# Plain shift on the halo of the second h, u outputs masked in PSUM, and two modulation products ahead of the weight split

## The diff under test

The second h takes the plain shift on all its 258 columns: `h_hi` and `h_lo` are made with one operation each for a block, not two, and `halo_shift` and `halo_bias` are gone, with eight ScalarE operations that made the former. In their place ScalarE multiplies the first two columns of each u output from the fourth pair on by the mask, in PSUM, and VectorE waits for that ahead of its taps. In steps 32 and 33 VectorE reduces the step's modulation block before the step's weight split, not after it.

```diff
--- before.py
+++ after.py
@@ -165,6 +165,11 @@
     if j < 5 * NK:
         return TILES + 2 + (j - 2 * NK) * (U_UP + 1 - TILES - 2) // (3 * NK - 1)
     return U_UP + 12 + 4 * (j - 5 * NK)
+
+
+def blocks_at(s):
+
+    return [j for j in range(2 * NK, len(ADA_BLOCKS)) if ada_step(j) == s]
 
 
 def v_shift_step(i):
@@ -227,8 +232,6 @@
         ones = sb("ones", [P, P])
         mod_sum = sb("mod_sum", [P, 6 * NK])
         scale_bias = sb("scale_bias", [P, 2, NK])
-        halo_bias = sb("halo_bias", [P, NK])
-        halo_shift = sb("halo_shift", [P, NK])
         scale = sb("scale", [P, 2, NK])
         gate = sb("gate", [P, 2, NK])
         ps = ctx.enter_context(nc.psum_tensor("ps", [P, BANKS, 512], F32))
@@ -317,7 +320,7 @@
 
         v_hi_made, v_ready = sem("v_hi_made"), sem("v_ready")
         v_shift_hi_made, v_shift_ready = sem("v_shift_hi_made"), sem("v_shift_ready")
-        rescaled, u_shifted = sem("rescaled"), sem("u_shifted")
+        rescaled, u_shifted, u_masked = sem("rescaled"), sem("u_shifted"), sem("u_masked")
         u_tapped, u_tap1, convolved, silu_made = sem("u_tapped"), sem("u_tap1"), sem("convolved"), sem("silu_made")
         gated, mid_hi_made, mid_ready, out_made = sem("gated"), sem("mid_hi_made"), sem("mid_ready"), sem("out_made")
 
@@ -452,9 +455,6 @@
 
                 v = 3 * stage * NK + k
                 act.wait_ge(ada_done, shift_done(stage, k))
-                if stage == 1:
-                    act.activation(halo_shift[:, k:k + 1], mod_sum[:, v:v + 1], ACT.Identity, scale=cols[:, V_MASK:V_MASK + 1],
-                                   bias=halo_bias[:, k:k + 1])
                 act.activation(shift[:, stage, k:k + 1], mod_sum[:, v:v + 1], ACT.Identity,
                                bias=cols[:, V_ADA + v:V_ADA + v + 1]).then_inc(shift_made, 1)
 
@@ -477,8 +477,7 @@
             def make_h_hi(k):
                 act.wait_ge(shift_made, NK + k + 1)
                 act.wait_ge(scaled, k + 1)
-                act.activation(h_hi[:, k, HALO:2 * HALO], h[:, k % H_RING, 0:HALO], ACT.Identity, bias=halo_shift[:, k:k + 1])
-                act.activation(h_hi[:, k, 2 * HALO:N1], h[:, k % H_RING, HALO:N2], ACT.Identity, bias=shift[:, 1, k:k + 1]
+                act.activation(h_hi[:, k, HALO:N1], h[:, k % H_RING, 0:N2], ACT.Identity, bias=shift[:, 1, k:k + 1]
                                ).then_inc(h_hi_made, 1)
 
             def copy_c(k):
@@ -521,6 +520,7 @@
                 else:
                     act.wait_ge(chunk_done, up_chunk(2 * f))
                     u = ps[:, 2 * f % BANKS, :]
+                    act.activation(u[:, 0:HALO], u[:, 0:HALO], ACT.Copy, scale=cols[:, V_MASK:V_MASK + 1]).then_inc(u_masked, 1)
                 if f >= Z_RING:
                     act.wait_ge(mid_ready, f - Z_RING + 1)
                 tap = V_FC + 2 * NF + f
@@ -539,7 +539,7 @@
             act.wait_ge(c_spread, 1)
             act.activation(cond[:].rearrange("p (b n) -> p b n", b=2), ps[:, 0:2, :], ACT.Silu).then_inc(cond_made, 1)
             split(0)
-            act.wait_ge(bias_made, 1)
+            act.wait_ge(bias_made, 2)
             for k in range(NK):
                 make_scale(0, k)
                 if k > 0 and k not in RAW_UNITS:
@@ -615,6 +615,10 @@
                 dve.scalar_tensor_tensor(out=block_of, in0=block_of, scalar=1.0, in1=cond[:], op0=ALU.mult, op1=ALU.mult,
                                          accum_out=mod_sum[:, v * NK + k:v * NK + k + 1]).then_inc(ada_done, 1)
 
+            def add_blocks(s):
+                for j in blocks_at(s):
+                    add_up(j)
+
             def make_gate(which):
                 v = (2 + 3 * which) * NK
                 dve.wait_ge(ada_done, (GATE1_DONE, GATE2_DONE)[which])
@@ -665,11 +669,8 @@
 
                 dve.wait_ge(shift_made, NK + k + 1)
                 dve.wait_ge(h_hi_made, NK + k + 1)
-                for cut, by in ((slice(0, HALO), halo_shift[:, k:k + 1]), (slice(HALO, N2), shift[:, 1, k:k + 1])):
-                    to = slice(cut.start + HALO, cut.stop + HALO)
-                    op = dve.scalar_tensor_tensor(out=h_lo[:, k, to], in0=h[:, k % H_RING, cut], scalar=by,
-                                                  in1=h_hi[:, k, to].bitcast(F32), op0=ALU.add, op1=ALU.subtract)
-                op.then_inc(h_ready, 1)
+                dve.scalar_tensor_tensor(out=h_lo[:, k, HALO:N1], in0=h[:, k % H_RING, 0:N2], scalar=shift[:, 1, k:k + 1],
+                                         in1=h_hi[:, k, HALO:N1].bitcast(F32), op0=ALU.add, op1=ALU.subtract).then_inc(h_ready, 1)
 
             def split(n):
 
@@ -739,6 +740,8 @@
                     return cols[:, V_FC + i * NF + f:V_FC + i * NF + f + 1]
 
                 dve.wait_ge(u_tapped, f + 1)
+                if f >= V_PAIRS:
+                    dve.wait_ge(u_masked, f - V_PAIRS + 1)
                 dve.scalar_tensor_tensor(out=z(f), in0=u[:, 1:1 + OWN], scalar=tap(1), in1=z(f),
                                          op0=ALU.mult, op1=ALU.add).then_inc(u_tap1, 1)
                 dve.wait_ge(u_tap1, f + 1)
@@ -775,9 +778,7 @@
             for stage in range(2):
                 v, gain = V_ADA + (1 + 3 * stage) * NK, (V_GM, V_GF)[stage]
                 dve.scalar_tensor_tensor(out=scale_bias[:, stage, :], in0=cols[:, v:v + NK], scalar=1.0,
-                                         in1=cols[:, gain:gain + NK], op0=ALU.add, op1=ALU.mult)
-            v = V_ADA + 3 * NK
-            dve.tensor_scalar(halo_bias[:], cols[:, v:v + NK], cols[:, V_MASK:V_MASK + 1], None, ALU.mult).then_inc(bias_made, 1)
+                                         in1=cols[:, gain:gain + NK], op0=ALU.add, op1=ALU.mult).then_inc(bias_made, 1)
             dve.wait_ge(cond_made, 1)
             for k in range(NK):
                 add_up(2 * k)
@@ -828,6 +829,8 @@
                 for i in range(V_UNITS):
                     if v_shift_step(i) == s - 1:
                         make_v_shift_lo(i)
+                if s in (U_UP, U_UP + 1):
+                    add_blocks(s)
                 for n in splits_at(s)[1:] if s == TILES else splits_at(s - 1) if s > TILES + 1 else ():
                     split(n)
                 for k in range(2, NK):
@@ -848,13 +851,12 @@
                     if up_step(2 * f + 1) == s:
                         make_mid(f)
 
-                blocks = [j for j in range(2 * NK, len(ADA_BLOCKS)) if ada_step(j) == s]
-                for j in blocks:
-                    add_up(j)
+                if s not in (U_UP, U_UP + 1):
+                    add_blocks(s)
                 for d in range(NK):
                     if mixer_out_step(d) == s:
                         make_v_lo(d)
-                for j in blocks:
+                for j in blocks_at(s):
                     if j + 1 == GATE1_DONE:
                         make_gate(0)
                     if j + 1 == GATE2_DONE:
```

## The computation

```python
def rmsnorm(x, g):
    return x * lax.rsqrt(jnp.mean(x * x, axis=-1, keepdims=True) + RMS_EPS) * g

def conv_ffn(h, w_up, w_conv, w_down):
    u, g = jnp.split(h @ w_up, 2, axis=-1)
    return (jax.nn.silu(causal_dwconv(u, w_conv)) * g) @ w_down      # 3 taps

mod = silu(c) @ ada_w + ada_b                                        # 6 x 1024
sh1, sc1, gt1, sh2, sc2, gt2 = jnp.split(mod, 6, axis=-1)
h = rmsnorm(x, ln_mix_g) * (1.0 + sc1) + sh1
x = x + gt1 * short_conv_mixer(h, sc_in, sc_conv, sc_out)
h = rmsnorm(x, ln_ffn_g) * (1.0 + sc2) + sh2                         # the second h
x = x + gt2 * conv_ffn(h, ffn_up, ffn_conv, ffn_down)
```

## Baseline

| | us |
|---|---|
| median of 3 runs | 320.55 (320.29 to 321.08) |
| the profiled execution's own time | 322.13 |
| its span, slowest core (core 4) | 320.6 |
| spans of the eight cores | 318.8 to 320.6 |
| TensorE busy in the span | 302.1 (94%) |
| VectorE busy | 242.5 (76%) |
| ScalarE busy | 166.9 (52%) |

### Profiler output for the unedited kernel

One profiled execution on the slowest core, in us unless ns is written; L12 is line 12 of the kernel. 1 busy time (PEld: TensorE's weight loads), 2 busy tenths in 40 slices (PEclk: granted clock), 3 DMA queues, 4 the chain that ended last, 5 costly groups with the idle time before them and its releaser, 6 DMA issues.

```text
span 320.6 us, 7024 instructions; the slowest of 8 cores (318.8 to 320.6 us)
## 1 busy us (share of the span) xinstructions
PE 302.1 (94%) x2440; PEld 293.2 (91%) x2440; DVE 242.5 (76%) x410; ACT 166.9 (52%) x296; POOL 3.9 (1%) x10
## 2 busy tenths in 40 slices
PE   6887679999999999989999999999999999999996
PEld 3787668899999899989899999999999999999996
DVE  0689984889996999899779999977877774445510
ACT  2545545464435577767577766736465563333300
POOL 1200000000000000000000000000000000000000
PEclk9979999999999999999999999999999999999999
DMA  6999999999999999997638888976686677754000
GB/s 166 298 316 337 337 329 309 318 317 334 321 331 327 319 327 331 323 303 209 208 131 242 236 255 263 303 237 241 199 285 190 206 203 221 221 190 131 31 24 17
DMA packets 22645, 79.20 MB, mean 247 GB/s; under 512 B 2513, under 2 KB 3665, under 8 KB 22610
## 3 DMA queue, kind: packets, MB, share of 16 engines
q1 hardware_dynamic: 22610, 78.75, 77.3%
HBM read 77.69 MB, written 1.05 MB: 246 GB/s over the span
## 4 chain that ended last, share of the span: by engine, by line
PE 68%; DVE 10%; issue 8%; DMA 5%; ACT 5%; SPq 2%; DVEq 0%; ACTq 0%
PE ps L881 21%; PE ps L885 21%; PE ps L884 21%; PE ps L893 6%; DMA raw<-weights 5%; DVE ada L615 4%; DVE w_lo L677 3%; ACT w_hi L433 1%; SPq L378 1%; DVE h_lo L670 1%; DVE x L709 1%; ACT shift L458 1%; DVE h L660 1%; ACT sq L465 1%; ACT h_hi L470 1%
## 5 line engine op out<-in xcount | busy, mean ns | idle before, releaser
L881 PE MATMUL ps<-h_hi,w_hi 128*128 128x258 f32 (+2 forms) x448 | 126.8, 283 | 8.6 <-DVE h_lo L651 7.2
L885 PE MATMUL ps<-h_hi,w_lo 128*128 128x258 f32 (+2 forms) x448 | 125.5, 280 | 0.0
L884 PE MATMUL ps<-h_lo,w_hi 128*128 128x258 f32 (+2 forms) x448 | 125.1, 279 | 0.0
L433 ACT ACTIVATE w_hi<-raw 128x1024 fp32r<-128x1024 f32 x92 | 96.5, 1053 | 35.5 <-PE ps L881 25.3
L677 DVE TENSOR_TENSOR w_lo<-raw,w_hi 128x1024 fp32r<-128x1024 f32 x92 | 111.1, 1219 | 3.0 <-ACT w_hi L433 2.7
L881 PEld LDWEIGHTS ps<-h_hi,w_hi 128*128 128x128 f32 x448 | 84.4, 188 | 10.6 <-issue 10.5
L884 PEld LDWEIGHTS ps<-h_lo,w_hi 128*128 128x128 f32 x448 | 84.4, 188 | 0.1
L885 PEld LDWEIGHTS ps<-h_hi,w_lo 128*128 128x128 f32 x448 | 84.3, 188 | 0.0
L881 PE MATMUL ps<-mid_hi,w_hi 128*128 128x256 f32 (+2 forms) x288 | 80.9, 281 | 1.8 <-DVE mid_lo L721 1.0
L884 PE MATMUL ps<-mid_lo,w_hi 128*128 128x256 f32 (+2 forms) x288 | 80.0, 278 | 0.0
L885 PE MATMUL ps<-mid_hi,w_lo 128*128 128x256 f32 (+2 forms) x288 | 80.0, 278 | 0.0
(11 more groups left out here) (82 smaller groups left out, 208.4 us busy)
## 6 DMA issues: line engine op xcount, KB each, us to landing
raw<-weights SPq DMA_DIRECT2D x98, 512.0 KB, 6.4
ada<-ada_t SPq DMA_DIRECT2D x48, 512.0 KB, 15.2
x<-x_t SPq DMA_DIRECT2D x2, 520.0 KB, 5.5
out_t<-work SPq DMA_DIRECT2D x8, 128.0 KB, 3.3
cols_sb<-cols SPq DMA_DIRECT2D x1, 77.5 KB, 9.6
work<-c_row SPq DMA_DIRECT2D x1, 4.0 KB
```

The costliest lines, as they stand in the source:

```text
L433: act.activation(row_of(w_hi_rows, n), raw[:, n % RAW, :], ACT.Copy).then_inc(w_hi_made, 1)
L881: first = pe.matmul(out_cols, hi, v_hi, start=start, stop=False)
L884: pe.matmul(out_cols, hi, v_lo, start=False, stop=False)
L885: op = pe.matmul(out_cols, lo, v_hi, start=False, stop=stop)
```

## A guess before measuring

TensorE was taken to bound the kernel from the mixer's output on; closing three waits (1.0, 0.6, 0.6 us) gives 2.2 us at most, taken as 1.9 us: 320.55 - 1.9 = 318.6 us, range 317.8 to 320.2 us.

## On the chip

Run time went down by 0.71%.

The changed kernel takes 318.25 us (median; 317.99 to 318.91), the kernel before 320.56 us beside it. The ratio is 0.9929, with a 95% interval of 0.9915 to 0.9943: 2.3 us less, between 1.8 and 2.7.

What follows compares the result with a forecast made beforehand.

Steps and rivals of the forecast that it cites:

- the last split shift columns: V stage's fourth unit: TensorE waits 1.0 us; earlier modulation block and halo_shift's leaving ScalarE were to close it.
- the last squares: TensorE's 0.6 us wait, longer of two, nearly closes as columns VectorE awaited come up to 0.5 us earlier.
- the second h's low part: TensorE's 0.6 us wait for its last two blocks goes, with VectorE's eight small operations dropped and its earlier start.
- The three waits are 2.2 us together: On TensorE's path: shift columns 1.0 us, last squares 0.6 us, second h's low part 0.6 us; 2.2 us at most.
- Two terms: TensorE's waits for the split shift columns, 1.0 us, and for the second h's low part, 0.6 us.
- The third term: Here TensorE's wait for the last squares, forecast as 0.6 us and nearly closed; listed second in the prediction.
- a rest of 0.2 to 0.3 us may stay: V stage's wait for the split shift columns may keep this much; so 1.9 us was taken, not 2.2 us.
- VectorE drops eight small operations of 0.13 us each by starts, 1.0 us in all: Second h's low part: VectorE saves 1.0 us and starts the stretch over 1 us earlier, closing TensorE's 0.6 us wait.
- the third wait: Here TensorE's 0.6 us wait for the last two blocks of the second h's low part, not the squares.
- ScalarE loses some 0.3 us for each halo_shift: Ahead of each shift; columns VectorE awaited 0.27 us twice before the last squares come up to 0.5 us earlier.
- The mask's 19 operations cost nothing: Up stage: one added two-column ScalarE operation per pair priced at nothing; TensorE has no wait, ScalarE 64% busy.
- The way to a slower end: Mask lengthens ScalarE-VectorE chain some 0.3 us a pair; VectorE, 91% busy, falls behind: near 322.4 us; chance of slower 0.05.

## Afterwards

### Why the prediction was right, and where its terms were off

The forecast was 318.6 us, faster, by the closing of three waits of TensorE: for the last split shift columns (1.0 us), for the last squares (0.6 us) and for the second h's low part (0.6 us). 318.25 us was measured, 2.3 us less than before.

**The main cause.** The gain is two waits of TensorE, one in the v stage (the first six outputs of up, made before the norm is known) and one right behind it, and they had different owners. The wait for the second h's low part is owned by the small operations on its halo, eight on ScalarE and eight on VectorE: with those alone gone, TensorE's seventh up unit, the first that reads the second h, fell from 3.87 to 2.85 us and the kernel was 1.3 us faster (ratio 0.9955, 0.9938 to 0.9972). The wait for the split shift columns is closed by either of two things, the earlier modulation blocks (14.03 to 13.11 us from the spreading of the norm to the seventh up unit, 0.95 us of time) or the leaving of halo_shift, the masked shift, from ScalarE's queue (14.03 to 13.12 us, 1.3 us of time, more than these stretches show but with an interval of 0.8 to 1.7 us). They don't add: the plain shift without the new order took 318.13 us, the new order with eight unread halo_shift operations 318.09 us, the whole change 318.25 us. So the plain shift is the change that counts, and the new order adds nothing to it that these times show.

**"The three waits are 2.2 us together": the sum was near, its terms were not.** Two terms were too small, by 0.3 and 0.4 us, and the third was too large, by about 0.5 us of its 0.6 us. That they cancelled was luck. The two were too small since the idle time ahead of a row of TensorE is not the whole cost of a stop. The timeline of TensorE before, core 4 (start, duration, engine, line, operation, idle time before), at the end of the second h's low part:

```profile
153.00 0.28 PE L885 MATMUL ps<-h_hi,w_lo 128*128 128x258 f32 x1
153.46 0.36 PE L881 MATMUL ps<-h_hi,w_hi 128*128 128x258 f32 x1 [0.18 <-DVE h_lo L670]
153.65 0.28 PE L884 MATMUL ps<-h_lo,w_hi 128*128 128x258 f32 x1
153.77 0.28 PE L885 MATMUL ps<-h_hi,w_lo 128*128 128x258 f32 x1
154.44 0.36 PE L881 MATMUL ps<-h_hi,w_hi 128*128 128x258 f32 x1 [0.39 <-DVE h_lo L670]
154.63 0.28 PE L884 MATMUL ps<-h_lo,w_hi 128*128 128x258 f32 x1
```

Starts follow each other by 0.12 us where nothing waits, while a row lasts 0.28 us. (The ends of these rows are modelled by the profile, so the starts are what to go by.) The idle time is counted from the row's end, so a stop costs 0.16 us more than it says, and 0.07 us more again in the start that follows (0.19, not 0.12). The two stops show 0.18 and 0.39 us and cost 0.41 and 0.62 us, 1.03 us in all, which is what the unit lost. The wait for the shift columns, on the same core:

```profile
141.08 0.28 PE L885 MATMUL ps<-mid_hi,w_lo 128*128 128x260 f32 x1
142.40 0.35 PE L881 MATMUL ps<-mid_hi,w_hi 128*128 128x260 f32 x1 [1.04 <-DVE mid_lo L721]
142.59 0.28 PE L884 MATMUL ps<-mid_lo,w_hi 128*128 128x260 f32 x1
```

It showed 1.04 us, with starts 1.32 us apart, and cost 1.32 - 0.12 + 0.07 = 1.27 us. These two terms alone are 2.3 us, the measured gain; as means over the eight cores the two stretches lost 1.17 and 1.03 us. The Trainium skill, "TensorE: Matmul & The Clock Gate", section "Step-by-step: what each phase is for", says that a matmul's drain overlaps the fill of the next, so that a lone matmul takes longer than its share of a stream; the trace agrees as far as rows with modelled ends can, 0.28 us for one against 0.12 us from start to start.

The third term, 0.6 us for the squares, was too large. That wait was read from one core of one execution; with the code ahead of it unchanged and only the two modulation blocks behind it moved, it was on two cores of eight, not six. The leaving of halo_shift has some part in it, as forecast, but a small one. In the four kernels that compute halo_shift the wait was 0.4 to 0.6 us and came on 11 of 32 cores, in the four that don't 0.2 us on 2 of 32. Yet the stretch from the first squares to the last was 17.1 us, as a mean, in the three other kernels with halo_shift (17.59 us in the one profile of the kernel before) and 17.0 us in the four without it. The two other terms leave some 0.1 us of the measured gain for the third, which the interval of 1.8 to 2.7 us can't make exact.

**"The wait for the columns closes by the order and by halo_shift; a rest of 0.2 to 0.3 us may stay":** right in cause, but either alone nearly does it, and together no rest stays: the wait is gone on all eight cores of the changed kernel. A rest of 0.4 us stays on four cores with the plain shift alone, of 0.3 us on three with the order alone.

**"VectorE drops eight small operations of 0.13 us each by starts, 1.0 us in all, and the third wait goes":** right in the size and in the wait, but ScalarE's part was left out. From the start of the first low part to that of the last, VectorE took 153.81 - 143.87 = 9.94 us before (core 4) and 149.70 - 140.72 = 8.98 us after (core 0), 0.96 us less, and on all cores the seventh unit is down to 2.8 to 2.9 us. The rows of the last block before, core 4, show the path from h by ScalarE back to VectorE:

```profile
152.29 0.49 DVE L660 SCALAR_TENSOR_TENSOR h<-x,scale,rstd 128x258 f32<-128x258 f32 x1
152.88 0.30 ACT L480 ACTIVATE h_hi<-h,halo_shift 128x2 fp32r<-128x2 f32 x1 [0.76 <-DVE h L660]
153.08 0.49 ACT L481 ACTIVATE h_hi<-h,shift 128x256 fp32r<-128x256 f32 x1
153.68 0.22 DVE L670 SCALAR_TENSOR_TENSOR h_lo<-h,halo_shift,h_hi 128x2 fp32r<-128x2 f32 x1 [0.37 <-ACT h_hi L481]
153.81 0.48 DVE L670 SCALAR_TENSOR_TENSOR h_lo<-h,shift,h_hi 128x256 fp32r<-128x256 f32 x1
```

Here VectorE waits for ScalarE, whose small operation holds the large one back by 0.20 us. From 152.29 us to 153.81 us the path takes 1.52 us, and 1.19 us after. So of the 0.96 us some 0.2 us are ScalarE's, and the rest is VectorE's. No run took away the small operations of one engine alone.

**"ScalarE loses some 0.3 us for each halo_shift":** right, but it cost time only in the old order. Put back unread in the new order, the eight operations made VectorE wait 0.27 us or so twice and 0.63 instead of 0.32 us a third time, ahead of small operations on split shift columns, and the kernel took the same time (318.09 us). The Trainium skill, "ScalarE: Activation LUTs", section "What ACT_TABLE_LOAD costs", puts an activation at 186 ns with immediate operands, and 93 ns more for each operand that is a column pointer; by that, an estimate, halo_shift with two is 372 ns and the plain shift with one 279 ns. The trace has 385 and 285 ns.

**"The mask's 19 operations cost nothing":** right. With them left out the kernel took 318.08 us, and the 163 us of the rest of the up stage and of down had the same length with the old kernel and with the new one (162.85 and 162.88 us). The way to a slower end, a longer chain from ScalarE to VectorE, was real only in its first link: in the pair read, ScalarE's tap operation starts 0.16 us later for the mask's, and TensorE has no wait for it.

### What to carry to other kernels

Price a stop of TensorE by the distance between starts, not by the idle time of its row: here it cost 0.23 us more in each of three stops. Look at a wait on all cores, and in a second execution, before it goes into a sum: the one for the squares came on six cores of eight in one profile and on two in another, with the same code ahead of it. Where two changes shorten the same wait, time each alone, since the second may have nothing left to close. A few columns that need a treatment of their own may be better left in the large operation, and treated where the engine waits anyway: here 19 operations on ScalarE in a stretch where it waits for TensorE took the place of 16 on the halo and 8 of halo_shift where TensorE waited, and cost no time.

### What the runs showed of the hardware that was not expected

The two halo columns cost VectorE no time inside the larger operation (478 ns for 258 columns, 484 ns for 256 before), but 0.13 us of its queue as an operation of their own. After a stop, TensorE's second matmul starts 0.19 us behind the first instead of 0.12 us (the first's row is 0.35 to 0.36 us long instead of 0.28 us, with a modelled end), at a granted clock of 1.00 (the level of 2.4 GHz) on both sides of the stop.
